# A first mixer in a new order: latent branch ahead, other products between the attention's steps, scores two heads ahead

**Profiler page.** One profiled execution on the slowest core, in us unless ns is written; L12 is line 12 of the kernel. 1 busy time (PEld: TensorE's weight loads), 2 busy tenths in 40 slices (PEclk: granted clock), 3 DMA queues, 4 the chain that ended last, 5 costly groups with the idle time before them and its releaser, 6 DMA issues.

```text
span 1319.9 us, 28254 instructions
## 1 busy us (share of the span) xinstructions
PE 1023.4 (78%) x12800; PEld 776.7 (59%) x12800; DVE 334.0 (25%) x709; ACT 272.9 (21%) x543; POOL 38.9 (3%) x68
## 2 busy tenths in 40 slices
PE   5977998876858676775599999988778575857675
PEld 3945676664646454554488878766456364635552
DVE  3355331121111111111366546331111111111011
ACT  3444231010000000000454544521001000001001
POOL 2013200000000000000000000000000000000000
PEclk9985699898978798888799999999999888989897
DMA  9631089999999999999975445599999999999995
GB/s 316 256 128 64 1 355 382 425 427 425 426 427 425 428 425 427 425 427 425 353 306 192 155 164 192 211 383 428 426 425 426 426 427 426 428 426 426 427 426 212
DMA packets 55323, 458.48 MB, mean 347 GB/s; under 512 B 4977, under 2 KB 14385, under 8 KB 30497
## 3 DMA queue, kind: packets, MB, share of 16 engines
q1 hardware_dynamic: 54512, 455.06, 83.6%
q0 software_dynamic: 688, 1.58, 0.5%
HBM read 455.58 MB, written 1.05 MB: 346 GB/s over the span
## 4 chain that ended last, share of the span: by engine, by line
PE 49%; DMA 42%; DVE 4%; issue 2%; POOL 1%; ACT 1%; another core or an unknown queue 1%; SPq 1%; DVEq 0%; PEldq 0%; POOLq 0%; ACTq 0%
DMA ring<-in_w_down 30%; PE wk L964 8%; PE wk L980 7%; PE wk L1005 5%; PE wk L662 4%; PE wk L666 4%; PE wk L665 4%; DMA ring<-in_w_gate 4%; DMA ring<-in_w_in_o 4%; DMA ring<-in_w_up 4%; PE total L948 2%; PE wk L649 2%; PE total L662 2%; PE total L666 2%; PE total L665 2%
## 5 line engine op out<-in xcount | busy, mean ns | idle before, releaser
L980 PE MATMUL wk<-ring,xg 128*32 128x128 f32 x8192 | 288.5, 301 | 122.5 <-DMA ring<-in_w_up 62.5
L980 PEld LDWEIGHTS wk<-ring,xg 128*32 128x32 f32 x8192 | 250.2, 121 | 167.8 <-DMA ring<-in_w_up 72.0
L1005 PE MATMUL wk<-ring,hidT 128*32 128x256 f32 x2048 | 160.8, 463 | 112.9 <-DMA ring<-in_w_down 74.7
L1005 PEld LDWEIGHTS wk<-ring,hidT 128*32 128x32 f32 x2048 | 73.6, 128 | 185.7 <-issue 164.4
L964 PEld LDWEIGHTS wk<-sel,xn 128*128 128x128 f32 x512 | 123.5, 334 | 10.7 <-issue 10.0
L964 PE MATMUL wk<-sel,xn 128*128 128x128 f32 x512 | 124.3, 403 | 2.5 <-PE wk L1005 2.5
L1723 DVE TENSOR_TENSOR hid<-wk,act_g 128x128 f32<-128x128 f32 x64 | 24.0, 375 | 379.9 <-ACT act_g L1339 379.9
L1485 DVE TENSOR_TENSOR slot_parts<-ring,slot_parts 128x1024 fp32r<-128x1024 f32 (+1 forms) x78 | 97.4, 1302 | 41.3 <-ACT slot_parts L1170 41.1
L1734 DVE COPY ye<-wk 32x256 f32<-32x256 f32 x128 | 54.3, 424 | 210.2 <-PE wk L1005 209.4
L1339 ACT ACTIVATE act_g<-wk 128x128 f32<-128x128 f32 x64 | 17.8, 277 | 432.8 <-PE wk L980 432.8
L1346 ACT ACTIVATE ye<-wk 32x256 f32<-32x256 f32 x128 | 47.8, 374 | 286.6 <-PE wk L1005 285.8
(11 more groups left out here) (297 smaller groups left out, 1021.4 us busy)
## 6 DMA issues: line engine op xcount, KB each, us to landing
ring<-in_w_gate SPq DMA_DIRECT2D x64, 2048.0 KB, 45.8
ring<-in_w_up SPq DMA_DIRECT2D x64, 2048.0 KB, 47.5
ring<-in_w_down SPq DMA_DIRECT2D x64, 2048.0 KB, 45.8
ring<-in_w_in_o SPq DMA_DIRECT2D x8, 2048.0 KB, 9.2
ring<-in_w_in_o SPq DMA_DIRECT2D x8, 1024.0 KB, 12.4
ring<-in_w_out_o SPq DMA_DIRECT2D x4, 2048.0 KB, 7.8
ring<-in_w_in_e SPq DMA_DIRECT2D x3, 2048.0 KB, 18.7
ring<-in_w_out_e SPq DMA_DIRECT2D x2, 2048.0 KB, 13.1
```

What stands on the lines that cost most here:

```text
L980: last = nc.tensor.matmul(wk[0][32 * j:32 * j + 32, part * P:(part + 1) * P], xe[:, k, :], w_[:, k, j * P:(j + 1) * P], start=(k == 0), st ...
L1005: last = nc.tensor.matmul(wk[3][32 * j:32 * j + 32, 0:256], hidT[:, k, :], wd[:, k, j * 256:(j + 1) * 256], start=(k == 0), stop=(k == 3))
```

**Timings so far.**

- median of 3 runs: 1323.44 us (1322.73 to 1325.55)
- the profiled execution: 1321.74 us, its span 1319.9 us
- PE busy, mean granted clock: 1023.4 us, 0.887 of full
- DMA moved: 458.48 MB, mean 347 GB/s
- first mixer to the last output product: 0 to 183.7 us
- first unit of MoE 0 used: 206.9 us
- first product of the second mixer: 653.9 us

**Reference program.**

```python
def even_mixer(h, ...):                      # layer 0
    z = h @ w_in                             # c_q 256, c_kv 128, k_pe 32, q_f, k_f, v_f 512 each, f_logit 8
    q = rmsnorm(c_q, ln_q) @ w_uq            # latent branch: 8 heads of 64 + 32 (rope)
    kv = rmsnorm(c_kv, ln_kv) @ w_ukv        # 8 heads: 64 key + 64 value columns
    log_f = log_sigmoid(f_logit + b_f); cum = cumsum(log_f)
    o_a, o_b = block_attention(q, k, v, q_f, k_f, v_f, cum)   # 8 latent heads, 8 forgetting heads
    return concatenate([o_a, o_b]) @ w_out
# layer 1: odd_mixer (4 retention heads), products with w_in (1024 x 6144) and w_out (2048 x 1024)
# hier_moe, after each mixer: 32 experts, SwiGLU 1024 -> 512 -> 1024, top 2 of one group for each token
```

**Change tried.** The diff, cut to its core. The order on PE and the ACT and DVE lists that go with it:

```diff
-        att_pe = ["S0", "S1", "S2"]
+        ATT_FILL = {1: ["KF1"], 2: ["CU"], 3: ["CT", "VF0"], 5: ["VF1"]}
+        att_pe = ["S0", "S1"]
         for a in range(16):
-            att_pe += [f"T{a}"] + ([f"S{a + 3}"] if a < 13 else []) + ([f"O{a - 1}"] if a else [])
-        att_pe += ["O15"]
+            att_pe += ATT_FILL.get(a, []) + [f"T{a}"]
+            att_pe += ([f"S{a + 2}"] if a < 14 else []) + ([f"O{a - 1}"] if a else [])
+        att_pe += ["O15", "U0"]
-        PE = Steps(N["mix0"]["pe"] + ["Z0", "Z1", "QF0", "QF1", "KF0", "KF1", "VF0", "VF1", "CU", "CT", "CQ", "CK",
-                                      "QA0", "QB0", "QA1", "QB1", "KN0", "KN1", "KN2", "KN3", "VM0", "VM1",
+        PE = Steps(N["mix0"]["pe"] + ["Z0", "Z1", "QF0", "CQ", "CK", "QF1", "QA0", "QB0", "QA1", "QB1",
+                                      "KN0", "KN1", "KN2", "KN3", "VM0", "VM1", "KF0",
...
+            def beside(a):
+                if a == 0:
+                    feature_major(2, 2, acc[1])
+                if a == 1:
+                    feature_major(2, 3, acc[1]).then_inc(pe_s, PE.done("KF1"))
+                if a == 2:
+                    value_rows(0, (0, 1))
...
+                if a == 12:
+                    even_out(0, 1, 0, 2, 2)
+                if a == 13:
+                    even_out(1, 0, 0, 0, 1)
+                    even_out(1, 0, 1, 0, 1)
+                if a == 14:
+                    even_out(1, 1, 0, 0, 1)
+                if a == 15:
+                    pe.wait_ge(dve_s, V.at("o5"))
+                    seed(1, 1)
+                    even_out(0, 1, 1, 0, 2)
+            for a in range(2):
                 scores(a)
             for a in range(16):
-                tb = turned(a)
+                beside(a)
                 pe.wait_ge(pool_s, G.at(f"n{a}"))
...
-                if a < 13:
-                    scores(a + 3)
+                if a < 14:
+                    scores(a + 2)
                 if a:
                     weigh(a - 1)
```

`beside(a)` issues, ahead of T of head a, the second half of KF (steps 0 and 1), CU and CT (2 and 3), VF (2 to 5), and from step 6 four seeds and 17 pieces of the output product; 15 pieces are left behind O15. The scores use two banks, `wk[0]` and `wk[1]`, the transposes one, `wk[2]`. On DVE the pair's copy and the low parts change places with the next scores:

```diff
-            for a in range(16):
+            def logits(a):
                 dve.wait_ge(pe_s, PE.at(f"S{a}"))
...
-                if a:
-                    invert(a - 1)
-                if a % 2 == 0 and a > 2:
-                    drain_o(a // 2 - 2)
-                if 3 <= a < 11:
-                    even_low_of(5 + (a - 3) // 4, 4, (a - 3) % 4)
-            invert(15)
-            drain_o(6)
+            logits(0)
+            logits(1)
+            even_low_of(3, 4, 2)
+            invert(0)
+            invert(1)
+            even_low_of(3, 4, 3)
+            for a in range(16):
...
+                if a >= 3 and a % 2:
+                    drain_o((a - 3) // 2)
+                if a < 14:
+                    logits(a + 2)
+                    if 3 <= a < 11:
+                        even_low_of(5 + (a - 3) // 4, 4, (a - 3) % 4)
+                    invert(a + 2)
             drain_o(7)
```

The loads, with the slots renamed so that each unit still follows the last reader of its slot, and the second mixer's start:

```diff
-        EVEN_SLOT = (0, 1, 2, 3, 4, 5, 0)
+        EVEN_SLOT = (0, 1, 2, 3, 4, 1, 0)
-        MOE_SLOTS = ((1, 2, 3, 8, 10, 5, 7, 0, 9, 6, 4), (5, 7, 0, 6, 4, 1, 3, 2, 8, 10, 9))
+        MOE_SLOTS = ((2, 8, 3, 5, 10, 1, 7, 0, 9, 6, 4), (1, 7, 0, 6, 4, 2, 3, 8, 5, 10, 9))
...
+            left_at = ("KF1", "S7", "VF1", "VF1", "O15", "U0", "U0", "OUT0:1", "U0", "OUT0:1", "OUT0:1")
             for u in (0, 1, 2, 3, 4, 5, 6, 8, 7, 9, 10):
+                sp.wait_ge(pe_s, PE.at(left_at[u]))
...
-            sp.dma_start(odd[:, :], consts_odd).then_inc(odd_in, 16)
             for j in range(4):
                 moe0_left(odd_parts(j)[1])
                 load_odd(j)
+                if j == 0:
+                    sp.dma_start(odd[:, :], consts_odd).then_inc(odd_in, 16)
...
-            odd_low_of(0, 0)
-            odd_low_of(0, 1)
             dve.wait_ge(gain_in[0], 16)
             for c in range(TC):
                 summed(c)
                 tt(xn[:, c, :], total[:, c, :], gain_o[:, :], ALU.mult).then_inc(dve_s, V.done(f"mix1:xn{c}"))
+            odd_low_of(0, 0)
             low_xT("mix1")
+            odd_low_of(0, 1)
```

More of the change, by code:

```diff
@@ L358, in build @@
                   + att_act + N["ffn0"]["act"] + router_act(0) + N["mix1"]["act"] + N["ffn1"]["act"] + router_act(1)
                   + N["fin"]["act"])
-        att_dve = []
+        att_dve = ["s0", "m0", "s1", "m1", "r0", "r1"]
         for a in range(16):
[L362 to L365, removed]
+            att_dve += {1: ["KF1"], 2: ["CU"], 3: ["CTl"], 5: ["VF1"]}.get(a, [])
+            att_dve += [f"oh{(a - 3) // 2}", f"o{(a - 3) // 2}"] if a >= 3 and a % 2 else []
+            att_dve += [f"s{a + 2}", f"m{a + 2}", f"r{a + 2}"] if a < 14 else []
@@ L720, in _ @@
-            hi, lo = (shaped(part[s_], UNIT, DC) for s_ in even_parts(3))
-            for c in range(TC):
-                pe.wait_ge(act_s, A.at(f"QF{c}"))
-                split_project(wk[2 + c][:, :], ex_tok(c), lambda k: (hi[:, k, :], lo[:, k, :]), even_half(3)
-                              ).then_inc(pe_s, PE.done(f"VF{c}"))
-            pe.wait_ge(pe_s, PE.at("VF1"))
-            pe.sem_inc(even_used, 1)
-            pe.wait_ge(dve_s, V.at("logf"))
-            pe.wait_ge(dve_s, V.at("KF0"))
@@ L737, in _ @@
-            last.then_inc(pe_s, PE.done("CT"))
+                cols = slice(m * P, (m + 1) * P)
+                return split_project(bank[:, (m % 2) * SEQ:(m % 2 + 1) * SEQ],
+                                     lambda k: (hi[:, k, cols], lo[:, k, cols]), ex_all, even_half(u))
+            for m in range(2):
+                last = feature_major(1, m, wk[2])
+            last.then_inc(pe_s, PE.done("QF0"))
+            pe.wait_ge(dve_s, V.at("kpe"))
+            pe.wait_ge(act_s, A.at("Z1"))
@@ L852, in even_out @@
                 cols = slice(hf * 512, (hf + 1) * 512)
+                for k in range(first, first + n):
+                    even_half(5 + u)(k)
+                    pe.wait_ge(dve_s, V.at(f"o{4 * u + k}"))
                 return split_project(acc[2 * c + hf][:, :],
@@ L856, in even_out, with value_rows @@
                                      n=n, first=False, last_one=(u == 1 and first + n == 4))
-            for a in range(3):
+            def value_rows(c, quarters):
+                hi, lo = (shaped(part[s_], UNIT, DC) for s_ in even_parts(3))
+                for k in range(2 * quarters[0], 2 * quarters[-1] + 2):
+                    if k % 2 == 0:
+                        even_half(3)(k // 2)
+                    for n, (st, mv) in enumerate(((exh, hi), (exh, lo), (exl, hi))):
+                        last = nc.tensor.matmul(acc[2 if c == 0 else 0][:, :], st[:, k, tok(c)], mv[:, k, :],
+                                                start=(k == 0 and n == 0), stop=(k == DC - 1 and n == 2),
+                                                skip_group_check=True)
+                return last
@@ L1206, in _ @@
             last.then_inc(act_s, A.done("sq4"))
+            act.wait_ge(dve_s, V.at("ms4"))
+            nc.scalar.activation(r4, s4, ACT.Sqrt).then_inc(act_s, A.done("std4"))
             even_high_of(2)
```

306 lines of the change are left out of this document (157 added, 149 removed).

**Predicted.** Expert-unit loading by DMA bounds the experts, so the first mixer gains only by releasing that stream earlier. 32.7 + 3.4 + 3.5 = 39.6 us off 1323.44 gives 1283.8, forecast 1284, range 1276 to 1294.

**After the run.** Run time went down by 3.0%.

The changed kernel takes 1283.94 us (median, 1283.37 to 1285.56) against 1323.09 beside it: a ratio of 0.9703 with a 95% interval of 0.9686 to 0.972. The prediction was 1284. The profiled execution took 1284.09 us with a span of 1282.1, 37.8 less than before.

The account below looks back on a forecast made before the run.

Parts of the forecast that it names:

- S0: First mixer's first scores: expected at 65.4 us instead of 87.60, mainly as half of KF, VF, CU and CT move behind.
- The attention: First mixer, from first scores to the last head's output: 70.9 us expected, against 81.32 before.
- The sum of PE's own work: Attention: heads and moved-in products at full clock, 68.6 us, setting the stretch's length if they cover the heads' chain.
- T0's wait: First head's transposes, at the attention's start: PE waits 2.3 us, having little work to stand behind.
- The copy on DVE: Attention: DVE waits 37.8 us for outputs before copying pairs; about half of PE's 11.5 us idle goes with it.
- the latency rival: Attention: a pair of heads still takes 10.2 us as before, so about 1301 us in all; chance 0.13.
- Full clock: Attention: PE taken at full clock, against 0.64 before; a tenth of the work at half clock would be 6.9 us.
- the half-clock rival: Attention: waits between short products keep PE at its lower clock, 1352 us in all; chance 0.05.
- From O15 to the experts: Last head's output to first expert unit's use: 33.4 us instead of 38.0, removing 3.4 us of idle stream.
- The second mixer's start: Between MoE 0 and the second mixer: PE starts earlier, a gain of 3.5 us.
- the order on DVE: Second mixer's start: the gain's products go ahead of the low parts, a gain of 3.0 us.
- the landing: Second mixer's start: with the constants queued behind it, qk 0 may land up to 2.5 us earlier.

Follow-up runs that it names:

- experiment 11: Changed kernel, with KF's fourth quarter also ahead of the first head's transposes and the first reciprocal ahead of the low part: 1279.61 us.
- Experiment 6: Kernel before, with DVE's copy of a pair's output two steps later: 1300.54 us, ratio 0.9827.
- experiment 5: Changed kernel, with all seeds and pieces of the output product moved behind the last head's output; KF, CU, CT and VF stay beside heads: 1301.91 us.
- experiment 8: Kernel before, with two useless products added ahead of the transposes in steps 1 to 12: 1318.14 us, ratio 0.9963.
- experiment 9: Kernel before, with one useless product added ahead of the transposes in steps 1 to 12: 1314.16 us, ratio 0.9934.
- experiment 2: Changed kernel, with both second-mixer edits undone: constants ahead of qk 0, two low parts ahead of the product with the gain: 1289.56 us.
- experiment 1: Changed kernel, with the second mixer's constants again ahead of qk 0 in SP's queue: 1285.89 us.
- experiment 10: Kernel before, with only the second mixer's two edits (constants behind qk 0, product with the gain ahead of low parts): 1319.81 us, ratio 0.9977.
- experiment 12: Kernel of experiment 11, with x_high also cut behind two of qk 0's four high parts: 1276.02 us, ratio 0.964.

**Why the prediction was right.**

The total was right to 0.1 us; its terms were not all. Point by point:

- **S0** was to come at 65.4 and came at 62.88. PE stood idle 19.0 us ahead of S0 before (87.60 - 68.60) and 14.9 now (62.88 - 47.97), but 2.9 of that were already in the sum, as the waits of CT and of S0. What the sum left out is that the latent branch itself got shorter, 13.1 us of its own now against 15.3. Its first transposes, before and now, with the product behind them:

```profile
71.41 1.12 PE L741 MATMUL wk<-const,ring 128*128 128x128 f32 x4
...
73.72 5.43 PE L649 MATMUL wk<-ring,latents 128*128 128x384 f32 x16
```

```profile
37.16 0.60 PE L717 MATMUL wk<-const,ring 128*128 128x128 f32 x4
...
38.46 0.39 PE L661 MATMUL wk<-even_x_high,slot_parts 128*128 128x256 f32 x1
```

  They took 2.31 us behind CT's wait, at half clock, and take 1.30 without it: about half of the branch's gain. The rest lies at the ends of its products, behind which pieces of QF and KF follow now. Another 1.0 came ahead of QF's first product (31.08 against 32.09), and half of KF took 0.5 more than the 5.9 counted.
- **The attention** was to last 70.9 and lasted 74.28. The sum of PE's own work, 68.6, holds to 0.2: that is what experiment 11 takes when next to nothing waits (68.79, clock 1.00). Mis-sized was T0's wait: 3.88 instead of 2.3, as POOL's first n stood behind a reciprocal that in turn stood behind a low part that waited for ACT. And I had not priced that the clock falls behind such a wait: PE is busy 70.40 us in the attention and 68.19 in experiment 11, 2.2 more for the same instructions. O15 came at 137.16, against 136.3.
- **The copy on DVE**: I wrote that it was "about half" of 11.5 us of PE's idle time. Experiment 6 shows 22 us for it alone in the old order. The mechanism was right and the currency wrong: idle time fell by 3.3 us, PE's busy time by 19 through the clock. The earlier trace rows had a sign of it that I misread: PE is at 7 and 9 in slices 3 and 4, not between 6 and 8, so that it was busier there than I said, up to 155 us at half clock. The sum did not suffer, as it took full clock throughout; the latency rival (1301) would have been judged better with this known.
- **Full clock**, the doubtful factor, was right at 0.95, and experiments 5, 8 and 9 show why was the row to trust: with pieces or two useless products between the heads the clock comes back and stays (0.95 and 1.00). That a wait alone decides it, as the half-clock rival had it, they do not show. The kernel before, in its late heads:

```profile
138.00:148.00 10.00, 9.79 (x30) 6.29 (x31) 4.11 (x16) 3.70 (x15) 3.89 (x7) 0.50 0.00 1
```

  PE is all but full here at half clock, as it was full in experiment 5 (110 to 134 us), while heads of the same kind ran at full clock in experiment 6 (119 to 131), with waits of up to 0.47 us. In all three the level is that at which the stretch began; why heads alone keep either level stays open. The Trainium skill's rule (TensorE: Matmul & The Clock Gate, "HAM oscillation — how this bites in real kernels") pointed to short bursts with waits between them, and the trace agrees in part: 0.55 with short waits, 1.00 with useless products in them, but 0.50 with no wait at all in experiment 5.
- **From O15 to the experts**: 34.42 us to the first use (33.4 predicted, the router took 0.8 more), just the 34.4 of seven units, and the dip is all but gone. O15 to the end of MoE 0 fell from 472.12 to 468.97, 3.15 for the predicted 3.4.
- **The second mixer's start**: 6.03 us earlier, of which 1.67 came back (the first `w_out` load is issued 14.97 us behind the start, 13.30 before), 4.4 for 3.5. I had taken 3.0 for the order on DVE, and 0 to 2.5 for the landing against 1.1 to 1.5 for a low part. The order gives 3.0: PE starts 9.54 us behind the landing with the old one (before, experiment 2) and 6.52 or 6.53 with the new one (the change, experiments 1, 10 and 11). The landing came 3.0 earlier against MoE 0's last product, 2.7 by experiment 1. So PE began 6.75 us behind that product, where the prediction had named 9 to 10 as the sign of being right.
- **Not foreseen**: the router of layer 1 lost 1.6 us. Before and after, products that only keep PE running, and the selection behind them:

```profile
866.37 1.96 PE L916 MATMUL wk<-small,const 128*128 128x512 f32 x4
868.17 7.73 PE L964 MATMUL wk<-sel,xn 128*128 128x128 f32 x32
```

```profile
827.06 3.66 PE L944 MATMUL wk<-small,const 128*128 128x512 f32 x4
830.56 7.64 PE L992 MATMUL wk<-sel,xn 128*128 128x128 f32 x32
```

The clock fell there after the change (second block) and not before (first block), with the same instructions. Nothing in the change touches them, and in experiment 1, with the same first mixer, the four took 1.96 us again.

The ledger of the profiled executions: O15 31.8, stream 3.15, second mixer 6.03 - 1.67, router -1.6, rest 0.1: 37.8 of span. The sum had 39.6. The medians lie 39.15 apart (1323.09 - 1283.94), as the profiled run before was 1.4 us under its median and the one after 0.15 above, which closed most of the rest. So part of the closeness is luck: +2.5 at S0, -3.4 in the attention, +0.9 and -1.6 behind.

**What to carry to other kernels.**

Price a wait in front of short products twice: the time it stands, and the products behind it at half clock. In experiment 6 the second was six times the first; at T0 of the changed kernel it was about half of it (2.2 us behind a wait of 3.88). A sum of PE's own instructions at full clock was a good forecast of a stretch here, where the list held long products as other work beside the short ones. When a wait has two cures (move the waiting copy, or fill the wait), expect their gains not to add.

**What was not expected of the hardware.**

Adding 23.8 us of products to a stretch of 81 made it shorter by 7. And the clock falls at places that no edit touched: the last products of MoE 0 took 3.7 us in some profiles and 6.0 in others (experiments 1 and 12), the router's four from 2.0 to 3.8. This is worth about 2 us a time, more than some of the edits.
